# A dilated attention mixer whose queries score 512 selected keys, two heads at once in fp32 on 64x32 array tiles, in place of all 1024 keys one head at a time

## What was changed

Queries, keys and values are put in the order of their position modulo 4 (residue). A step now covers 128 queries of two heads, and per head 512 keys: the 256 of the query's own residue, and a window of 4 x 64 neighbouring positions. There are 32 steps for a sequence. Operands are plain fp32, without the split: a score matmul has 64 rows (one head), 32 stationary columns (the tile's queries of one residue) and 256 moving columns, so that 8 of them, two heads by four residues, address different 64x32 tiles of the array; there are 16 in a step. A value matmul has 64 stationary columns (one head) and 128 moving ones; four steps form a group with 32 of them.

```diff
-                def passes_a(e, q, k):
-                    return [(q2[e][:, q], k2[e][:, 0, k]), (q2[e][:, q], k2[e][:, 1, k])]
+                def scores_a(hp, t):
+
+                    e, G = hp % 2, hp * NT + t
+                    for local in range(2):
+                        for r in range(RES):
+                            q = slice(r * RLEN + t * RJ, r * RLEN + (t + 1) * RJ)
+                            for a in range(2):
+                                head = slice(a * HA, (a + 1) * HA)
+                                if local:
+                                    k = k2[e][head].rearrange("p (r j) -> p r j", r=RES)[:, :, window(t):window(t) + WIN]
+                                else:
+                                    k = k2[e][head, r * RLEN:(r + 1) * RLEN]
+                                to = slice(a * 512 + local * RLEN, a * 512 + (local + 1) * RLEN)
+                                mm = pe.matmul(pair[G % 2][r * RJ:(r + 1) * RJ, to], q2[e][head, q], k, start=True, stop=True)
+                    mm.then_inc(a_sc, 1)
...
+                def pv_a(g, quarter):
...
+                    acc = bank(6).rearrange("p (r t j) -> p r t j", r=RES, j=RJ)
+                    for i in range(4 * quarter, 4 * quarter + 4):
+                        part = i % 2
+                        for a in range(2):
+                            head = slice(a * HA, (a + 1) * HA)
+                            if i < 8:
+                                r = i // 2
+                                mm = pe.matmul(acc[head, r], v_res[e][:, i, head], pt[:, a, part, r], start=(i == 0), stop=False)
+                            else:
+                                tt = i // 2 - 4
+                                mm = pe.matmul(acc[head, :, tt], v_loc[e][:, part, g % 2 * GRP + tt, head], pt[:, a, 2 + part, :, tt],
+                                               start=False, stop=(i == 15))
...
+                def step_a(G):
+
+                    for a in range(2):
+                        pe.wait_ge(a_pr, s * (2 * STEPS) + (2 * G + a + 1))
+                        pe.wait_ge(a_ptd if a else a_pta, s * STEPS + (G + ONE))
+                        for k in range(4):
+                            if a == 1 and k == 3:
+                                if G + 1 < STEPS:
+                                    pe.wait_ge(a_pr, s * (2 * STEPS) + 2 * (G + 2))
...
+                            tr = pe.transpose(bank(4 + a)[:, k * P:(k + 1) * P], prob[G % 2][:, c:c + P], idn[:])
+                        tr.then_inc(a_pt, 1)
...
+                        scores_a((G + 3) // NT, (G + 3) % NT)
...
+                    if G >= GRP:
+                        pv_a(G // GRP - 1, G % GRP)
```

The row minimum and the exponential are done for each head apart, 512 columns at a time. The transposed probabilities are copied once, as fp32: the first head's by ACT, the second's by DVE (`step_a` on each):

```diff
+                    act.wait_ge(a_pt, s * (2 * STEPS) + (2 * G + 1))
+                    act.copy(pt_a[G // GRP % 2][:, 0, :, :, G % GRP, :],
+                             bank(4).rearrange("p (k r j) -> p k r j", k=4, r=RES)).then_inc(a_pta, 1)
...
+                    dve.wait_ge(a_pt, s * (2 * STEPS) + (2 * G + 2))
+                    dve.tensor_copy(pt_a[G // GRP % 2][:, 1, :, :, G % GRP, :],
+                                    bank(5).rearrange("p (k r j) -> p k r j", k=4, r=RES)).then_inc(a_ptd, 1)
```

```diff
-                act.copy(at_hi[:, :, t * P:(t + 1) * P], src[:].rearrange("p (k n) -> p k n", k=NK)).then_inc(s_ahi, 1)
+                act.copy(at_hi[:, :, t * P:(t + 1) * P].rearrange("p k (r j) -> p k r j", r=RES),
+                         src[:].rearrange("p (k j r) -> p k r j", k=NK, r=RES)).then_inc(s_ahi, 1)
...
-            with pe.Fori(0, N_SEQ) as s:
+            for s in range(N_SEQ):
```

More of the change, by code:

```diff
@@ L31 @@
 NEG_HUGE = -1e30
-MASK_W = 2 * S - P
+RES = 4
+RJ = P // RES
+RLEN = S // RES
+WIN = 2 * RJ
+MASK_RES = 2 * RLEN - RJ
+MASK_W = MASK_RES + 3 * RES * WIN
+PAIRS = HEADS // 2
+STEPS = PAIRS * NT
+GRP = 4
+GROUPS = STEPS // GRP
 SCALE_A = float(HA) ** -0.5
@@ L828, in _ @@
             tile_stats(1, 0)
-            with act.Fori(0, N_SEQ) as s:
+            for s in range(N_SEQ):
                 xb = s * (4 * NT)
@@ L851, in _ @@
                     if t + 1 < NT:
-                        act_hi(t + 1, pair[2], tb + t + 1, at_hi)
+                        act_hi_by_residue(t + 1, pair[2], tb + t + 1)
                     if t + 2 < NT:
@@ L952, in _, with prob_tile_a, evict_a, step_a @@
                 end(act)
+                def prob_tile_a(G):
+                    for a in range(2):
+                        act.wait_ge(a_max, s * (2 * STEPS) + (2 * G + a + 1))
+                        if a == 1 and G >= 2:
+                            act.wait_ge(a_pt, s * (2 * STEPS) + 2 * (G - 1))
+                        col = slice(a * 512, (a + 1) * 512)
+                        act.activation(prob[G % 2][:, col], pair[G % 2][:, col], ACT.Exp, bias=mx_a[:, G % 4, a:a + 1], scale=-1.0,
+                                       accum_out=den_a[:, G // GRP % 2, G % GRP, a:a + 1]).then_inc(a_pr, 1)
+                def evict_a(g):
+                    act.wait_ge(a_pv, s * GROUPS + (g + 1))
+                    act.copy(ot_a[:].rearrange("p t r j -> p r t j"), residues(bank(6))).then_inc(a_ot, 1)
+                def step_a(G):
+                    if G + 1 < STEPS:
+                        prob_tile_a(G + 1)
+                    else:
+                        act.wait_ge(a_pt, s * (2 * STEPS) + 2 * G)
+                        prob_tile(0, b0, 0)
+                    if G % GRP == 0 and G >= 2 * GRP:
+                        evict_a(G // GRP - 2)
+                    act.wait_ge(a_pt, s * (2 * STEPS) + (2 * G + 1))
+                    act.copy(pt_a[G // GRP % 2][:, 0, :, :, G % GRP, :],
+                             bank(4).rearrange("p (k r j) -> p k r j", k=4, r=RES)).then_inc(a_pta, 1)
                 def prob_tile(e, n, t):
@@ L1172, in _ @@
             dve.wait_ge(s_const, 16 * 2)
-            with dve.Fori(0, N_SEQ) as s:
+            for s in range(N_SEQ):
                 xb = s * (4 * NT)
```

345 lines of the change are left out of this document (242 added, 103 removed).

## What the kernel has to compute

```
DILATED_CONFIGS = ((128, 1), (512, 4), (2048, 16))
...
        radius = window // 2 // dil
        ls = s // dil
...
    wts = jax.nn.softmax(jnp.stack(lses, axis=0), axis=0)
    out = jnp.sum(wts[..., None] * jnp.stack(outs, axis=0), axis=0)
```

## The kernel as it stood

| | before |
|---|---|
| median of 3 runs (lowest to highest) | 2978.45 us (2978.37 to 2979.74) |
| the profiled execution: its time | 2978.79 us |
| its span, first to last instruction | 2977.0 us |
| PE busy, share of the span | 2892.4 us, 97% |
| PE weight loads | 2499.9 us, 84% |
| DVE busy | 1785.7 us, 60% |
| ACT busy | 1235.2 us, 41% |
| POOL busy | 59.0 us, 2% |
| mean granted TensorE clock | 0.991 |

### Its profile

One profiled execution on the slowest core, in us unless ns is written; L12 is line 12 of the kernel. 1 busy time (PEld: TensorE's weight loads), 2 busy tenths in 40 slices (PEclk: granted clock), 3 DMA queues, 4 the chain that ended last, 5 costly groups with the idle time before them and its releaser, 6 DMA issues. The chain is left out here.

```text
span 2977.0 us, 44369 instructions
## 1 busy us (share of the span) xinstructions
PE 2892.4 (97%) x15776; PEld 2499.9 (84%) x15776; DVE 1785.7 (60%) x2376; ACT 1235.2 (41%) x2021; POOL 59.0 (2%) x132
## 2 busy tenths in 40 slices
PE   7899999999999999999988999999999999999998
PEld 7688999989888888888776889999898888888887
DVE  6546987773544445445566479877735544444456
ACT  5326877772421222222353168777724212222223
POOL 0000000000000000000000000000000000000000
PEclk9999999999999999999999999999999999999999
DMA  4766323311211111112147663333112111111112
GB/s 154 265 190 163 92 74 101 74 43 36 64 45 62 42 42 49 49 43 70 63 145 264 185 162 86 106 74 69 42 36 65 59 48 42 47 45 49 49 64 78
DMA packets 220868, 255.83 MB, mean 86 GB/s; under 512 B 21840, under 2 KB 171216, under 8 KB 220752
## 3 DMA queue, kind: packets, MB, share of 16 engines
q1 hardware_dynamic: 167568, 199.25, 23.6%
q10 hardware_dynamic: 53184, 55.06, 5.5%
HBM read 190.82 MB, written 63.44 MB: 85 GB/s over the span
## 5 line engine op out<-in xcount | busy, mean ns | idle before, releaser
L462 PE MATMUL pair<-at_hi,wu_hi 128*128 128x512 f32 x1408 | 549.0, 390 | 5.7 <-DVE at_lo L1143 5.2
L462 PE MATMUL pair<-at_hi,wu_lo 128*128 128x512 f32 x1408 | 548.5, 390 | 0.0
L462 PE MATMUL pair<-at_lo,wu_hi 128*128 128x512 f32 x1408 | 548.4, 389 | 0.0
L1307 DVE TENSOR_TENSOR pt_lo<-pair,pt_hi 128x512 fp32r<-128x512 f32 x512 | 329.8, 685 | 113.3 <-ACT pt_hi L966 113.1
L966 ACT CAST pt_hi<-pair 128x512 fp32r<-128x512 f32 x512 | 275.7, 589 | 139.9 <-PE pair L641 131.9
L462 PEld LDWEIGHTS pair<-at_hi,wu_hi 128*128 128x128 f32 x1408 | 264.7, 188 | 62.3 <-DVE at_lo L1143 5.7
L1454 DVE TENSOR_TENSOR x<-pair,x 128x1024 f32<-128x1024 f32 x176 | 215.0, 1222 | 167.5 <-PE pair L462 167.5
L462 PEld LDWEIGHTS pair<-at_hi,wu_lo 128*128 128x128 f32 x1408 | 264.7, 188 | 54.9
L462 PEld LDWEIGHTS pair<-at_lo,wu_hi 128*128 128x128 f32 x1408 | 264.6, 188 | 54.9
L956 ACT ACTIVATE prob<-pair,mx 128x1024 f32<-128x1024 f32 x256 | 289.3, 1130 | 0.4 <-issue 0.4
L462 PE MATMUL pair<-wd_hi,h_hi 128*128 128x512 f32 x704 | 274.3, 390 | 1.2 <-DVE x L1454 1.2
(11 more groups left out here) (161 smaller groups left out, 5239.8 us busy)
## 6 DMA issues: line engine op xcount, KB each, us to landing
ust<-in_w_up SPq DMA_DIRECT2D x88, 512.0 KB, 3.8
ust<-in_w_down SPq DMA_DIRECT2D x44, 512.0 KB, 4.0
k<-d_ka SPq DMA_DIRECT2D x64, 256.0 KB, 5.3
wst<-in_w_in SPq DMA_DIRECT2D x15, 1024.0 KB, 5.5
xt<-in_x_seqs SPq DMA_DIRECT2D x18, 512.0 KB, 3.6
d_qn<-slot ACTq DMA_DIRECT2D x16, 512.0 KB, 5.1
d_kn<-slot ACTq DMA_DIRECT2D x16, 512.0 KB, 5.7
d_vb<-slot ACTq DMA_DIRECT2D x16, 512.0 KB, 6.0
```

Of the source, the lines that this page charges most:

```text
L462: mm = pe.matmul(dst, lhs, rhs, start=(i == 0), stop=(i == n - 1))
L1307: dve.tensor_tensor(pt_lo[t // 2 % 2][dst], bank(4 + hb).rearrange("p (k n) -> p k n", k=4), pt_hi[t // 2 % 2][dst].bitcast(F32), ALU.subt ...
```

## Forecast, written ahead of the run

PE bounds mixer A: 128 steps (365.4 us) become 64 of 3.2 us (204.8), 160.6 less, plus 2 for value loads: 2978.8 - 160.6 + 2 = 2820 us. Range 2782 to 2930, with 52% on 2800 to 2850.

## On the chip

Change in run time: -4.7%.

The changed kernel takes 2838.06 us (median of 4 runs, 2834.37 to 2840.08), the kernel before 2979.08 us beside it: a ratio of 0.9525, 95% interval 0.9509 to 0.9542. It is faster, by 141 us, and lies 18 us above the predicted 2820, inside the range. The profiled execution took 2838.97 us, with a span of 2837.2.

A forecast was written before the change was run, and what follows sets the result against it.

The forecast's parts named there:

- The bound and what can be saved: Mixer A: PE is the bound; all that can be saved lies in 128 steps of 2.855 us, 365.4 us.
- The price of an fp32 column: Mixer A's scores and values: a plain fp32 product costs 1.77 ns a column, bounds 0.86 and 3.44.
- Rivals 1: Mixer A: fp32 streams at 0.86 ns, ACT and DVE become the step, 2.6 to 2.85 us; 2782 to 2798 us; 8%.
- rival 3: Mixer A: fp32 costs four transposes, 3.44 ns a column; scores and values 1.76 us each, step 4.9, time 2929; 7%.
- Side by side: Mixer A's 16 score matmuls on 8 tiles run as two rounds of 256 columns, 0.91 us a step.
- rival 2: Mixer A: matmuls start no faster than 0.11 us a pair; scores 1.76 us, step 4.05, time 2875; 22%.
- the other half of rival 2: Mixer A's scores: only the four residues, not the two heads, run side by side; four rounds, 1.81 us; within the 22%.
- Rival 4: Mixer A: tiles don't run side by side; step 10.4 us, time 3279, or 3044 if only heads overlap; 10%.
- The switches: Mixer A on PE: three changes of tile shape a step at 0.1 us each, 0.3 us a step.
- The sum of a step: Mixer A: PE's terms give 3.11 us, plus 0.1 for waits: 3.2 us a step, 204.8 us for 64 steps.
- The values' loads: First pair's 13 value DMAs land at about 262, first wanted at about 263; 1 us a sequence, bounds 0 and 6.
- Strided reads: Phases 0 and 2: splits reading PSUM with a stride, taken to cost nothing; high end 71 us.

The follow-up runs named there:

- half of the products: Each score matmul covers 128 of its 256 keys and every second value matmul is missing, against the changed kernel: 2806.70 us.
- one-row-group kernel: Second head's scores computed from the first head's rows, so all 16 score matmuls use one row group's four tiles, against the changed kernel: 2882.02 us.
- two experiments: Two value quarters in every second step, with loads reordered and value waits split: 2813.10 us; values in two parts around the scores, against the changed kernel: 2846.89 us.
- both edits: Mixer B's first loads behind the third pair's queries and keys, and window values waited for two steps later, against the changed kernel: 2816.62 us.

## Afterwards

### Why the prediction was right, and where it was off

**The bound and what can be saved** held: PE stays the bound, and 64 steps of 3.18 us take the place of 128 of 2.855.

**The price of an fp32 column**, taken as four fp32r passes, 1.77 ns between 0.86 and 3.44, measured (1.02 - 0.59) / 256 = 1.68 ns (half of the products against all); 256 columns in 0.427 us are four cycles each at 2.4 GHz. The Trainium skill (FP8 and Floating Point Precision, TensorE Precision Notes) says that true fp32 is four passes through the array, and the rows agree. Rivals 1 and 3 fall with their ends of this price. A transpose costs (1.02 - 0.17) / 8 = 0.107 us for 128 columns, half of a product's price; the Trainium skill's factor of four for transpose mode (TensorE: Matmul & The Clock Gate, Terms), on which rival 3 leaned, is not what these rows show.

**Side by side**: 16 score matmuls start within 0.85 us, 0.053 apart on the mean, and with half of the products within 0.43, so 0.11 us is no floor (rival 2), and the one-row-group kernel shows eight tiles at work, not four (the other half of rival 2). Rival 4 falls with it.

**The switches** were taken at 0.1 us and cost 0.15 to 0.17: 0.15 by two experiments, 0.17 as what remains of 1.02 after two rounds of 0.427. The rule that I had set aside, that a change of the tiling mode drains TensorE (the Trainium skill, TensorEngine Tiling (Array Packing), Key Properties), has the cost right with the 0.16 that I had taken from the transposes' rows; that the engine drains no run shows, only the time. The earlier trace rows had shown one side of one switch, and that while the clock rose (it was 0.50 at 1588.4 to 1589.0 us), so the 0.13 us read there was no clean measure.

**The sum of a step** came out right, 3.18 against 3.2, by luck in part, because errors cancelled: switches 0.15 to 0.2 too low; products 0.11, transposes 0.03 and waits 0.1 too high. No wait for ACT or DVE stands in a steady step. Their 2.57 and 2.55 us were sums of mean durations, and too high: the steps without values take 2.05 us with all of their work but the output's, since the read of a sum or minimum lies beside the next instruction (on DVE a read of 0.14 us and the next reduction both start at 316.31).

**The values' loads are the step that failed**, the term of 1 us a sequence (bounds 0 and 6): 11.7 and 10.0 us were lost. The landing came out nearly right (about 262 predicted, 263.3 measured), but by luck: the first load is issued at 252.16 us, not at 249.44, and the 13 land within 11.1 us, not 13, at the pace of SP's issuing and not of the DMA engines. Three more things were missed. I let values be multiplied in all 64 steps at 3.2 us; the first four have none, so PE wants them at 259.3, not 263. Three of the four waits then brought the lower clock, which I didn't price: in the first sequence 4.5 of the 11.7 us are not waiting, but slow work behind it. And I looked at the first pair's values alone: 26 value DMAs on SP, and mixer B's loads behind them, made the keys of the third pair late by another 3.25 and 1.32 us. With both waits gone the kernel takes 2816.6 us, and the prediction without its 2 us for loads says 2818; mixer A then takes 161.8 us less than before, where the sum said 160.6.

**Strided reads** cost nothing, as taken: in phase 0 1.218 us on DVE and 1.010 on ACT.

### What to carry to other kernels

When steps get shorter, work out anew when each load is wanted: from the first steps, which lack the later stages, not from the mean step, and follow the queue behind the first load to the next one that somebody waits for. Removing one wait alone can make a kernel slower, if the next transfer in line is late by more; go through them in order until none is left. Narrow fp32 matmuls pay off where many tiles run side by side, but count 0.15 us or so for each change of the tiles' shape, and group stages of one shape.

### What was not expected of the hardware

- A matmul waits for its own tile and doesn't hold up those behind it on others: an order in which neighbours share a tile adds 0.05 us to a stage of 1.02.
- A plain fp32 matmul of 64x32 tiles leaves two records, x32 for 16, which must not be counted as matmuls.
- One DMA of many short pieces takes SP 0.65 us to issue, and a load issued while the DMA engines are full 5.13 us (in the kernel with both edits one pair of them 10.4), so SP itself comes late to what is next in its order.
- A wait of 4 us costs more than itself: behind it eight transposes took 1.90 us, at the lower clock level, in place of 1.02. And the lower level can come with no DMA waited for: in the kernel with one row group it held for 33 us of PE without a gap.
